# Seven block products for eight in the first feed-forward of an eight-core block kernel

### Which function is being tuned?

```python
D_MODEL, SEQ, D_FF, CONV_K = 1024, 1024, 2816, 3

def _channel_mixer(hn, w_up, ffn_conv_w, ffn_conv_b, w_down):
    f = jnp.einsum('btd,df->btf', hn, w_up)                # 1024 x 1024 by 1024 x 5632
    f = _causal_dwconv(f, ffn_conv_w) + ffn_conv_b         # 3 taps along the tokens
    gate, up = jnp.split(f, 2, axis=-1)
    return jnp.einsum('btf,fd->btd', jax.nn.gelu(gate) * up, w_down)

def first_block(x, ...):
    h = x + _rms_norm(_token_mixer(_rms_norm(x, pre_mix_g), ...), post_mix_g)
    ffn = _channel_mixer(_rms_norm(h, pre_ffn_g), w_up, ffn_conv_w, ffn_conv_b, w_down)
    return h + _rms_norm(ffn, post_ffn_g)                  # goes into the second block
```

### Which lines change?

Pairs 0 and 1 stay as they were. Each of the other 20 pairs is taken as a 2x2 block product: the weights as four blocks a11, a12 (gate, first and second four tiles of the inner dimension), a21, a22 (up), the activations as four blocks by inner half and token half. Seven products of sums of blocks (m1 to m7, 4 tiles each, 3 products of parts, 84 matmuls of 512 columns) stand for the eight block products. The four sums of activation blocks (t1 to t4) are made once by VectorE, with their high parts by ScalarE, low parts by VectorE, during pairs 0 and 1. The sums of weight blocks (s1 to s4) are made for every pair by GpSimd, the high parts of the seven weight blocks by ScalarE, the low ones by GpSimd, in eight slots. VectorE puts gate and up together from the seven PSUM halves (v, w, t, u1, g0, g1, u0), then applies the norm's factor from SBUF (sg, su); the first tap moves to ScalarE in these pairs. The activations f are written to DRAM, pair by pair, and h is written to DRAM before and read back after. The down products of all 22 f tiles follow behind all pairs as 44 units of 24 matmuls, accumulated in PSUM over all 22 tiles, by quarter (token half, four output tiles); f is read back from DRAM in halves, and its high and low parts are made for each half. VectorE's sums of down products fall away; a copy from PSUM for each result stays. The count of down matmuls stays 1056.

```diff
+PLAIN = 2
+NST = NF1 - PLAIN
+ST_SLOTS = 8
...
+        def st_slot(i):
+            place = i % ST_SLOTS
+            b = (U_ST + place // 6) % 2
+            if place < 4:
+                t, whole = (x[:, 4 + place, :].rearrange("p (k m) -> p k m", m=P) for x in (h_r, h))
+            else:
+                t, whole = (w_hi, w_lo)[place % 2][b], w_whole[(8, 16)[place % 2] + 4 * b]
+            return t[:, 0:4, :], t[:, 4:8, :], whole[:, 4:8, :]
...
+        PRODUCTS = ("m1", "m6", "m5", "m7", "m2", "m3", "m4")
+        def st_bank(q, name):
+            z = (4 + 7 * q + PRODUCTS.index(name)) % 8
+            return ps[z // 2][:, (z % 2) * HT:(z % 2) * HT + HT]
...
+            def weight_pair(q):
+                n = U_ST + 2 * q
+                gate, up = (w_raw[raw_slot(n + j)] for j in range(2))
+                a11, a12, a21, a22 = (t[:, 4 * j:4 * j + 4, :] for t in (gate, up) for j in range(2))
+                slot = {name: st_slot(7 * q + j) for j, name in enumerate(("a11", "s2", "s1", "s3", "a12", "s4", "a22"))}
+                place = {name: 7 * q + j for j, name in enumerate(("a11", "s2", "s1", "s3", "a12", "s4", "a22"))}
+                def low(name, whole):
+                    pool.wait_ge(*st_high.at(q, name))
+                    hi, lo, _ = slot[name]
+                    return nc.gpsimd.tensor_tensor(lo, whole, hi.bitcast(F32), ALU.subtract)
+                def whole(name):
+                    return slot[name][2]
+                def added(name, one, other, op):
+                    pool.wait_ge(*st_slot_free(place[name]))
+                    nc.gpsimd.tensor_tensor(whole(name), one, other, op).then_inc(*st_sum.inc(name))
+                for j in range(2):
+                    pool.wait_ge(w_landed[raw_slot(n + j)], RAW_LANDED[n + j])
+                low("a11", a11).then_inc(*st_low.inc("a11"))
+                added("s1", a21, a22, ALU.add)
+                pool.wait_ge(*st_sum.at(q, "s1"))
+                added("s2", whole("s1"), a11, ALU.subtract)
+                added("s3", a11, a21, ALU.subtract)
+                low("s3", whole("s3")).then_inc(*st_low.inc("s3"))
+                low("a12", a12).then_inc(*st_low.inc("a12"))
+                pool.wait_ge(*st_sum.at(q, "s2"))
+                added("s4", a12, whole("s2"), ALU.subtract)
+                low("s2", whole("s2")).then_inc(*st_low.inc("s2"))
+                low("s1", whole("s1")).then_inc(*st_low.inc("s1"))
+                low("s4", whole("s4")).then_inc(w_ready, 1)
+                low("a22", a22).then_inc(w_ready, 1)
...
+            def weight_pair(q):
+                b11, b21, b22 = ((u2_hi[:, k:k + 4, c], u2_lo[:, k:k + 4, c]) for k, c in ((0, HALVES[0]), (4, HALVES[0]), (4, HALVES[1])))
+                t1n, t2, t3 = ((t_hi[:, i], t_lo[:, i]) for i in range(3))
+                t4n = h_r[:, 0:4, 0:HT], h_r[:, 0:4, HT:]
+                n = U_ST + 2 * q
+                def bank_free(i):
+                    u = 7 * q + i - 8
+                    if u >= 0:
+                        return d_s.at(u // 7, ("v", "u1", "t", "g0", "g1", "u0")[u % 7 - 1]) if u % 7 else a_s1.at(u // 7, "s1")
+                    return (None, None, (half_var, 3), None, d_f.at(1, "evg"), d_f.at(1, "evg"), d_f.at(1, "evu"), d_f.at(1, "evu"))[u + 8]
+                for i, (name, x, ready) in enumerate((
+                        ("m1", b11, st_low.at(q, "a11")), ("m6", t2, st_low.at(q, "s2")), ("m5", t1n, st_low.at(q, "s1")),
+                        ("m7", t3, st_low.at(q, "s3")), ("m2", b21, st_low.at(q, "a12")), ("m3", b22, (w_ready, n + 1)),
+                        ("m4", t4n, (w_ready, n + 2)))):
+                    pe.wait_ge(*ready)
+                    if q == 0 and i == 1:
+                        pe.wait_ge(*d_tl.at(3, "lo4"))
+                    if bank_free(i) is not None:
+                        pe.wait_ge(*bank_free(i))
+                    hi, lo, _ = st_slot(7 * q + i)
+                    for k in range(4):
+                        for r, (w, y) in enumerate(((hi, x[0]), (hi, x[1]), (lo, x[0]))):
+                            ins = mm(st_bank(q, name), w[:, k, :], y[:, k, :], start=k + r == 0, stop=k == 3 and r == 2)
+                    ins.then_inc(*st_used.inc(name))
+            def down_unit(u):
+                q, i = u // DOWNS, u % DOWNS
+                n = U_D + u
+                hi, lo = weights_at(n)
+                pe.wait_ge(w_ready, n + 1)
+                if q % 2 == 0:
+                    pe.wait_ge(*d_fl.at(NF1 * (q // 2) + 2 * i + 1, "lo"))
+                for m in range(4):
+                    if i == 0:
+                        pe.wait_ge(*(d_f_last.at(4 * (q - 2) + m, "add") if q > 1 else
+                                     (d_s.at(NST - 2, "u0"), a_s1.at(NST - 1, "s1"), d_s.at(NST - 1, "v"), d_s.at(NST - 1, "u1"))[m] if q == 0 else
+                                     d_s.at(NST - 1, ("t", "g0", "g1", "u0")[m])))
+                    if (q, i, m) == (3, 0, 3):
+                        pe.wait_ge(half_var, 4)
                     for t in range(2):
+                        f_hi, f_lo, _ = f_slot(2 * i + t)
+                        for r, (w, x) in enumerate(((hi, f_hi), (hi, f_lo), (lo, f_hi))):
+                            ins = mm(down_bank(q, m), w[:, 4 * t + m, :], x, start=i + t + r == 0, stop=i == DOWNS - 1 and t == 1 and r == 2)
+                    if m == 3:
+                        ins.then_inc(w_used, 1)
+                    elif i == DOWNS - 1:
+                        ins.then_inc(dn1, 1)
...
+            up1(1, U_FFN1 + 2, (U_FFN1 + 2) % 2)
+            for q in range(NST):
+                weight_pair(q)
+            for u in range(4 * DOWNS):
+                down_unit(u)
...
+            def token_sums(j):
+                g, g2_ = pcol("pre_ffn_g", j), pcol("pre_ffn_g", j + 4)
+                t0, t1_ = HALVES
+                def whole(i):
+                    return t_whole[:, i, j, :] if i < 3 else h[:, j, t1_]
+                def step(name, dst, src, gain, other, op):
+                    V.scalar_tensor_tensor(out=dst, in0=src, scalar=gain, in1=other, op0=ALU.mult, op1=op).then_inc(*d_ts.inc(name))
+                dve.wait_ge(x12_done, j + 2)
+                step("t1", whole(0), h[:, j, t0], g, x12[j][:], ALU.subtract)
+                dve.wait_ge(*d_ts.at(j, "t1"))
+                step("t2", whole(1), h[:, j + 4, t1_], g2_, whole(0), ALU.add)
+                step("t3", whole(2), h[:, j + 4, t1_], g2_, x12[j][:], ALU.subtract)
+                dve.wait_ge(*d_ts.at(j, "t2"))
+                dve.wait_ge(h_out, H_OUT)
+                step("t4", whole(3), h[:, j + 4, t0], g2_, whole(1), ALU.subtract)
...
+            def token_lows(j):
+                for i in range(4):
+                    dve.wait_ge(*a_th.at(j, f"hi{i + 1}"))
+                    hi, lo, whole = (t_hi[:, i, j, :], t_lo[:, i, j, :], t_whole[:, i, j, :]) if i < 3 else (h_r[:, j, 0:HT], h_r[:, j, HT:], h[:, j, HT:])
+                    lo_of(lo, whole, hi).then_inc(*d_tl.inc(f"lo{i + 1}"))
...
+            def combined_pair(q):
+                p = q + PLAIN
+                g0, g1, u0, u1 = (t[:, 2 + c.start:2 + c.stop] for t in (fpg, fpu) for c in HALVES)
+                def step(name, dst, one, other, op):
+                    V.tensor_tensor(dst, one, other, op).then_inc(*d_s.inc(name))
+                dve.wait_ge(*a_s1.at(q, "s1"))
+                def bank(name):
+                    dve.wait_ge(*st_used.at(q, name))
+                    return st_bank(q, name)
+                step("v", v_st[:], m1_st[:], bank("m6"), ALU.add)
+                dve.wait_ge(*d_s.at(q, "v"))
+                step("w", g1, v_st[:], bank("m5"), ALU.subtract)
+                step("t", v_st[:], v_st[:], bank("m7"), ALU.add)
+                dve.wait_ge(*d_s.at(q, "t"))
+                step("u1", u1, v_st[:], bank("m5"), ALU.subtract)
+                step("g0", g0, m1_st[:], bank("m2"), ALU.add)
+                step("g1", g1, g1, bank("m3"), ALU.add)
+                dve.wait_ge(*d_s.at(q, "g1"))
+                step("sg", fpg[:, 2:], fpg[:, 2:], rs[:], ALU.mult)
+                if q == NST - 1:
+                    for j in range(4, 8):
+                        f_low(0, j)
+                step("u0", u0, v_st[:], bank("m4"), ALU.add)
+                dve.wait_ge(*d_s.at(q, "u0"))
+                step("su", fpu[:, 2:], fpu[:, 2:], rs[:], ALU.mult)
+                dve.wait_ge(*a_sg.at(q, "cg1"))
+                taps(p, 0, cg, fpg, d_s, q, ("cg1", "cg2", "cg3"), first=False)
+                dve.wait_ge(*a_sg.at(q, "cu1"))
+                taps(p, 1, cu, fpu, d_s, q, ("cu1", "cu2", "cu3"), first=False)
+                dve.wait_ge(*d_s.at(q, "cu3"))
+                dve.wait_ge(*a_sg.at(q, "gelu"))
+                step("prod", cu[:], cu[:], cg[:], ALU.mult)
...
+            for j in range(2):
+                token_sums(j)
+            token_lows(0)
+            plain_pair(0)
+            token_lows(1)
```

(173 more changed lines are left out.)

333 lines of the change are left out of this document (183 added, 150 removed).

### Where does the old version spend its time?

The page is one execution under the profiler, slowest core; times in us unless marked ns, Lnnn a source line. Parts: engine busy times, 40 slices in busy tenths (PEclk is TensorE's granted clock), DMA queues, the critical chain, the costliest instruction groups (busy, mean ns, idle before and its releaser), DMA issues.

```text
span 1716.1 us, 24728 instructions; the slowest of 8 cores (1702.6 to 1716.1 us)
## 1 busy us (share of the span) xinstructions
PE 1665.0 (97%) x10684; PEld 1294.8 (75%) x10684; DVE 1043.9 (61%) x1114; ACT 524.3 (31%) x697; POOL 396.0 (23%) x158
## 2 busy tenths in 40 slices
PE   7999999989999999999999999999999999999997
PEld 5777788867676768888888888888886677656775
DVE  5576779633366867557557566566574933233787
ACT  5344311133344441111111111111112630044676
POOL 2444432222323211222222222222222055000000
PEclk9999999999999999999999999999999999999999
DMA  5122353445427301111111111111111012593994
GB/s 188 49 93 92 93 165 101 133 131 155 129 65 228 114 25 49 50 49 50 49 50 49 50 49 48 42 46 49 50 49 49 13 50 75 163 327 114 300 333 151
DMA packets 78236, 174.58 MB, mean 102 GB/s; under 512 B 26536, under 2 KB 33064, under 8 KB 78128
## 3 DMA queue, kind: packets, MB, share of 16 engines
q1 hardware_dynamic: 49648, 149.50, 27.0%
q10 hardware_dynamic: 28480, 23.50, 4.4%
HBM read 153.55 MB, written 19.40 MB: 101 GB/s over the span
## 4 chain that ended last, share of the span: by engine, by line
PE 88%; DVE 6%; DMA 2%; issue 2%; ACT 1%; POOL 1%; SPq 0%; ACTq 0%; DVEq 0%; POOLq 0%
PE ps L757 40%; PE ps L1144 13%; PE ps L1220 5%; PE ps L1432 4%; PE ps L971 3%; PE ps L1104 3%; PE ps L1294 3%; PE ps L874 2%; PE ps L1117 2%; PE ps L907 1%; PE ps L814 1%; PE ps L1308 1%; PE ps L1242 1%; DVE own_lo L1535 1%; PE ps L989 1%
## 5 line engine op out<-in xcount | busy, mean ns | idle before, releaser
L730 POOL TENSOR_TENSOR w_lo<-w_raw,w_hi 128x1024 fp32r<-128x1024 f32 x117 | 296.0, 2530 | 717.8 <-ACT w_hi L2377 715.1
L757 PE MATMUL ps<-u_hi,w_hi 128*128 128x512 f32 x1072 | 336.5, 395 | 14.7 <-DVE w_lo L1535 10.6
L757 PE MATMUL ps<-u_lo,w_hi 128*128 128x512 f32 x1072 | 331.5, 390 | 0.0
L757 PE MATMUL ps<-u_hi,w_lo 128*128 128x512 f32 x1072 | 330.9, 390 | 0.0
L757 PEld LDWEIGHTS ps<-u_hi,w_hi 128*128 128x128 f32 x1072 | 200.9, 189 | 64.8 <-DVE w_lo L1535 11.0
L757 PEld LDWEIGHTS ps<-u_lo,w_hi 128*128 128x128 f32 x1072 | 202.1, 189 | 42.5
L757 PEld LDWEIGHTS ps<-u_hi,w_lo 128*128 128x128 f32 x1072 | 201.8, 188 | 42.4
L2377 ACT ACTIVATE w_hi<-w_raw 128x1024 fp32r<-128x1024 f32 x83 | 87.8, 1058 | 357.4 <-PE ps L757 212.7
L716 POOL TENSOR_TENSOR w_hi<-w_raw,cst 128x1024 fp32r<-128x1024 f32 x34 | 88.4, 2601 | 318.6 <-PE ps L757 142.7
L1904 DVE TENSOR_TENSOR o<-o,ps 128x1024 f32<-128x1024 f32 x72 | 87.5, 1215 | 44.2 <-PE ps L1144 43.8
L1144 PE MATMUL ps<-f_hi,w_hi 128*128 128x512 f32 x320 | 99.7, 393 | 0.1
(11 more groups left out here) (360 smaller groups left out, 2845.7 us busy)
## 6 DMA issues: line engine op xcount, KB each, us to landing
w_raw<-weights SPq DMA_DIRECT2D x120, 512.0 KB, 3.5
ring<-own_weights SPq DMA_DIRECT2D x114, 512.0 KB, 14.0
x<-xT SPq DMA_DIRECT2D x8, 512.0 KB, 12.9
o_scr<-o_st ACTq DMA_DIRECT2D x16, 256.0 KB, 5.2
o<-o_scr SPq DMA_DIRECT2D x4, 1024.0 KB, 9.3
h<-xT SPq DMA_DIRECT2D x16, 256.0 KB, 5.4
bon_scr<-q ACTq DMA_DIRECT2D x4, 512.0 KB, 2.8
kap_scr<-k_st ACTq DMA_DIRECT2D x4, 512.0 KB, 3.0
```

The source lines that it names most:

```text
L730: nc.gpsimd.tensor_tensor(lo[:], w_raw[s][:], hi[:].bitcast(F32), ALU.subtract).then_inc(w_ready, 1)
L757: ins = mm(acc[:, c], w[s][:, k, :], x[:, c], start=start and j == 0, stop=stop and j == 2)
```

### How fast was the old version?

| | |
|---|---|
| timed, median of 3 runs | 1734.89 us (1733.55 to 1738.49) |
| the profiled execution's own time | 1717.92 us |
| its span, slowest core (all 8: 1702.6 to 1716.1) | 1716.1 us |
| granted clock of the cores | 0.994 to 0.999 |
| busy: TensorE, VectorE, ScalarE, GpSimd | 97%, 61%, 31%, 23% |
| share of the chain that ended last: PE, DVE | 88%, 6% |
| PE waits, 560 to 680 us (about the start of the feed-forward) | 2.5 us for w_lo of GpSimd, 0.9 us for u_lo of VectorE |
| PE waits, 1280 to 1440 us (about its end) | 3.1 us for w_lo, 3.5 us for squares of ScalarE, 1.4 us for f_lo |

### What was predicted before the run?

TensorE was taken to bound the feed-forward and still bound each combined pair: 1734.9 - 54.6 (matmuls) + 19 (start) + 2 (down products begin) - 4 (end) = 1697 us, range 1681 to 1716.

### What happened to the run time?

Change in run time: +1.0%.

The changed kernel took 1754.27 us as the median of its runs, against 1734.22 us for the kernel before: ratio 1.0104, 95% interval [1.0074, 1.0134]. It is slower by about 18 us, where 1697 us was forecast. Medians count every execution; in some, one die shows a lower granted clock and the time is several per cent longer, and these are left out of all ratios and of the differences given between kernels. Measured once more, on a chip where the kernel before took 1722.03 us, it took 1737.87 us: ratio 1.0092 [1.0059, 1.0124].

A forecast was written before the change was run, and what follows sets the result against it.

The forecast's parts named there:

- What TensorE saves: Combined pairs: 12 of 96 matmuls fewer in each of 20 pairs, 240 at 0.228 us, 54.6 us off.
- The condition that was set: Combined pairs: the other engines keep up with 84 matmuls, 19.1 us a pair, so TensorE still bounds the pair.
- GpSimd at 14.5 us a pair: Combined pairs: eleven operations on 128x512 at half of 2420 ns, 13.3 us, nearer 14.5 with fixed costs.
- VectorE at 13.9 us: Combined pairs: seven evictions at 684 ns, two scalings and a product at 1226 ns, four taps at 1345 ns.
- a slow operation that had left VectorE: Combined pairs: the first tap, 2828 ns, no longer counts in VectorE's time.
- The way to the other side: Combined pairs: GpSimd's halves at 2.0 us, pair 22.9 us or more, time about 1765 to 1775 us; slower 0.06.
- The start: Pairs 0, 1 and first combined pair: pair 1 some 7 us later, some 12 us idle over two waits; 19 us lost.
- 2 us of loss forecast where they begin: Where the down products begin: about 2 us lost.
- 4 us of gain at the end: At the end: norm of the first token half done behind the last quarter, saving about 4 us of waits.

The follow-up runs named there:

- the second execution: The changed kernel unaltered, measured again on another chip beside the kernel before: 1737.87 us, ratio 1.0092.
- The four variants: The changed kernel with weight sums narrowed (1690.13 us), taps narrowed (1696.01 us), twelve combined pairs, not twenty (1731.43 us), or weight and token sums narrowed (1677.09 us).

### Why was the prediction wrong?

- **The cause.** The change moves work from TensorE to GpSimd (eleven operations on 512 columns per combined pair) and to VectorE's operations on SBUF, and these two engines slow each other down. GpSimd became what bounds the stage: it was busy for 269.31 of 280 us, and TensorE's waits there, 18.6 us from 760 to 1070 us, name it alone. With VectorE's four taps cut to 64 columns and GpSimd's work as it was, GpSimd's mean operation fell from 1.86 to 1.47 us and the kernel from 1737.9 to 1696.0 us; with GpSimd's four sums cut, to 1690.1 us, where the kernel before took 1721.6 us. Both cuts leave out computation, so neither is a kernel to use; either alone turns the loss into a gain.

- **What TensorE saves: right.** 240 matmuls at 0.228 us, 54.6 us, was the size of the gain. With weight and token sums both cut, the kernel was some 46 us faster than the kernel before (ratio 0.9721). The condition that was set, that the others keep up with 19.1 us a pair, did not hold.

- **The step that failed: GpSimd at 14.5 us a pair.** The price was half of a whole tile's 2420 ns and some fixed cost, eleven times, with no charge for what VectorE does meanwhile. Where the two do not meet it is right enough: 1.30 us each, 14.3 us. But 1.86 us was the mean in the kernel, 20.5 us a pair, and with the waits between them a pair took 21.0 us (251.9 us for the twelve combined pairs of a kernel with ten plain ones), not TensorE's 19.1. That is 0.9 us less than a plain pair's 21.9, so by that price 20 pairs gained about 17 us, not 54.6.

- **VectorE at 13.9 us: too low for the same reason.** Its taps were taken at 1345 ns and measured 1898 ns (gate) and 2256 ns (up), its product at 1226 ns and measured 2198 ns; busy for 236.16 of 280 us, it worked for some 17.7 us a pair. The steps with an input in PSUM measured 0.68 us, as foretold.

- **The row that gave it away.** In the kernel before, VectorE's first tap took 2828 ns and the other taps 1345 ns. The prediction called it a slow operation that had left VectorE. The timeline shows something else: it starts together with the one operation that GpSimd then does, and ends some 0.6 us behind it. In the few pairs where GpSimd started some 0.3 us later, or did nothing, the same tap took 0.81 us, and then it was GpSimd's operation that was longer, 2.76 against 2.39 us. Rows of the kernel before, core 0, of a common pair and then of such a one:

```profile
1001.89 2.39 POOL L730 TENSOR_TENSOR w_lo<-w_raw,w_hi 128x1024 fp32r<-128x1024 f32 x1 [7.84 <-ACT w_hi L2377]
```

```profile
1001.86 2.97 DVE L1884 TENSOR_SCALAR sq<-fpu,par 128x1024 f32<-128x1024 f32 x1
1004.75 1.21 DVE L1904 TENSOR_TENSOR o<-o,ps 128x1024 f32<-128x1024 f32 x1
```

```profile
1242.81 2.76 POOL L730 TENSOR_TENSOR w_lo<-w_raw,w_hi 128x1024 fp32r<-128x1024 f32 x1 [8.77 <-ACT w_hi L2377]
```

```profile
1242.51 0.81 DVE L1884 TENSOR_SCALAR sq<-fpu,par 128x1024 f32<-128x1024 f32 x1
```

  With GpSimd busy for 11 us in 50, that met few operations. With GpSimd busy nearly all the time, it meets nearly every one. The Trainium skill, page "SBUF — State Buffer", section "Who interferes with whom", says that a VectorE instruction with two SBUF inputs contends with a GpSimd instruction that reads SBUF, one with at most one such input and outside the two-port modes does not, and that beside a VectorE instruction in a two-port mode whoever issues first gets the shared pair for its whole instruction. This case's rows agree on the first two: 2.27 against 1.30 us for GpSimd, by what VectorE reads. The first tap, a TENSOR_SCALAR with one input in SBUF, fits the third: it ends 0.6 us behind GpSimd's whole operation, or goes first and lengthens that one.

- **The way to the other side was named, its price about right.** The prediction gave GpSimd 2.0 us an operation beside a busy VectorE, and a pair of 22.9 us, as the strongest rival, at 1765 to 1775 us. Measured were 1.86 us and 21.0 us, a kernel of 1754 us. It was given too small a chance. That its time lies so near is in part luck: by a pair of 21.0 us alone the forecast would have been 1697 + 20 x 1.9 = 1735 us, and most of the rest is what the clock and the down products cost, below.

- **The start: 19 us forecast, 19.5 us of waits, by two errors that cancel.** TensorE waited 10.1 us for VectorE to evict pair 0, behind the token sums, where 7 us was forecast, and 9.4 us before the first m6, where two waits were forecast at 12 us. What was left out is the clock. Core 2 shows a granted clock of 0.5 (1.2 GHz) for stretches of 13.7 and 10.2 us. About 8 us of the first and 5 us of the second lie inside the wait, where they cost nothing; then TensorE does 13 and 14 matmuls in 5.6 us each, in place of about 25, so the clock cost some 2.5 us behind each wait. TensorE alone, core 2 of the second execution:

```profile
637.90:643.50 5.60, 5.60 (x13) 0.50 0.01 1
675.60:681.20 5.60, 5.58 (x14) 0.52 0.00 1
```

  With token sums and weight sums both narrow the kernel was 15 us faster than with narrow weight sums alone. The Trainium skill, page "TensorE: Matmul & The Clock Gate", section "What's actually happening", has the array fall to 1.2 GHz when idle; the trace agrees.

- **The down products: 2 us of loss forecast where they begin, 4 us of gain at the end; together about 10 us lost.** From the first down product on it took 306.9 us to the next stage. The same work in the kernel before was worth 297 us (799.2 less 65.0 for pairs 0 and 1, by core 0, less 437.2 for 20 plain pairs). The trace shows 10.6 us of waits for low parts of weights near its beginning, behind a ScalarE wait of 11.6 us for a load of weights: the queue of SyncE issued one at 1099.1 us and the next at 1113.0 us, with loads of f between them. But most of the loss hangs on the two engines again: the same stretch took 299.0 us with GpSimd's sums cut, where the waits for low parts from 1030 us on came to 6.3 us, and 297.6 us with VectorE's taps cut, though in both a gap of over 14 us between two loads of weights was still there. By what path a lighter combined stage helps the down products is open, and so is how much of the 2 and the 4 us came true.

- **The sum of the stages, core 2.** Against what 0.2277 us a matmul is worth: combined pairs 52 us over (434.7 to 382.5, the wait before m6 and its clock, some 12 us, among them), pairs 0 and 1 some 10 us over (74.7 to 65.0), down products some 10 us over. That is 72 us against a gain of 54.6 us: 17 us slower, as the borders show (816.3 to 799.2). This accounts for where the time went; the terms for pairs 0 and 1 and for the down products were not each tested alone.

### What carries over to other kernels?

Before moving work to GpSimd, ask what VectorE reads while it runs: price the operations of both that have all operands in SBUF nearly as if they took turns (here 1.30 us became 2.27 us), and compare the sum of the two, not each by itself, with TensorE's period. An operation whose mean is twice that of its like in the same trace is a question to settle by the timeline, not a price to copy. A wait of TensorE of some 10 us cost more than itself: the granted clock stood at half for 5.6 us of matmuls behind it, some 2.5 us more. Count only the part of a half-clock stretch in which TensorE has work.

### What did the runs show of the hardware that was not expected?

- The turn-taking is regular. In the combined pairs the lengths of GpSimd's operations mostly fall near 1.30 and 2.27 us, and VectorE's taps beside them at about 2.25 us. Which engine pays can hang on 0.3 us: in the kernel before, VectorE's first tap took 2.97 us when it started 0.03 us before GpSimd's operation, and 0.81 us when it started 0.3 us before.

- A granted clock of 0.81 (13 of 16), between the two levels of 1.2 and 2.4 GHz. In the first execution of the changed kernel its records add up to some 60 to 75 us on cores 0 to 3, 154 us on cores 4 and 5 and 418 us on cores 6 and 7, also in stages that the change does not touch. There the slowest core was of the second die. Windows of that execution, core 7, after the combined pairs:

```profile
1150.00:1200.00 50.00, 50.00 (x222) 41.39 (x222) 7.55 (x7) 11.63 (x13) 22.58 (x10) 1.00 0.47 147
1200.00:1250.00 50.00, 50.00 (x204) 41.25 (x203) 28.16 (x22) 19.19 (x29) 20.00 (x9) 0.89 0.47 153
```

  TensorE was busy throughout in both rows, and did 18 fewer matmuls in the second. The four variants' profiles show no such stretch. The Trainium skill, page "TensorE: Matmul & The Clock Gate", section "Seeing it yourself", has a clock of 13/16 for a whole die under dense matmuls, held while the load lasts. Here the stretches came and went, and cores of one die differed, 154 us on two and 418 us on the other two; the measurement decides. That the low clock came from the change is not shown. It is not needed for the slower time, since on the second chip the kernel was 0.9% slower, and its profiled execution has none of it on the slowest core.
